# Attention scores: high parts of two banks made in the two row halves of the array, every second key block stored with its parts swapped

## The edit

A run of two banks that is at least 896 columns wide (512 + 384) is "paired": the first product of its two banks uses the high parts alone, 64 rows of the array each, rows 0 to 63 for an even block of 512 keys and rows 64 to 127 for an odd one. The low*low product is left out in these runs. The mixed products stay as they were, in all 128 rows. To bring the high part of odd key blocks to partitions 64 to 127, those blocks are loaded with the parts swapped, and the two query tiles swap roles for them. The keys beyond the first block are loaded in three pieces of two transfers each, where it was one piece of two transfers.

```diff
@@ -278,8 +278,9 @@
             sp.dma_start(tile[part].bitcast(F32), head_rows(mid[name], h, 0, tokens)).then_inc(sem, 16)
 
 
-def load_keys(sp, mid, h, tokens, dst, sem):
+def load_keys(sp, mid, h, tokens, dst, sem, swapped=False):
     for part, name in ((slice(0, DH), "qk_hi"), (slice(DH, P), "qk_lo")):
+        part = slice(DH - part.start, DH - part.start + DH) if swapped else part
         sp.dma_start(dst[part].bitcast(F32), head_rows(mid[name], h, W, tokens)).then_inc(sem, 16)
 
 
@@ -825,6 +826,7 @@
 
     SPARE = RING - 1
     SPARE_FILLS = 2 * GROUP
+    BOTH_HALVES = 512 + 384
     WT = 4
     STAGES = 3
     CHUNKS = SEQ // 512 + HEADS
@@ -1053,7 +1055,8 @@
                 load_keys(sp, mid, h, slice(0, TB), k_first[h % 2], k_first_in[h % 2])
 
             def load_rest_k(h):
-                load_keys(sp, mid, h, slice(TB, SEQ), k_rest, k_rest_in)
+                for n in range(1, SEQ // TB):
+                    load_keys(sp, mid, h, slice(n * TB, (n + 1) * TB), k_rest[:, :, (n - 1) * TB:n * TB], k_rest_in, n % 2 == 1)
 
             def load_v(h):
                 src = mid["v"][:, h * P:(h + 1) * P].rearrange("(t p) n -> p t n", p=P)
@@ -1455,15 +1458,25 @@
                         pe.wait_ge(exp_made, freed[s, m, n])
                     if (s, m, n) == first_spare[s // STEPS]:
                         pe.wait_ge(fill_read, filled(s // STEPS, SPARE_FILLS - 1))
+                    pieces = []
                     for k in range(key, key + width, 512):
                         wide = min(512, key + width - k)
                         at = bank * 512 + k - key
+                        keys = k_rest[:, m, k - TB:k - TB + wide] if k >= TB else k_first[s // STEPS % 2][:, m, 0:wide]
+                        alike, crossed = (q_lh, q_hl) if k // TB % 2 else (q_hl, q_lh)
+                        pieces.append((k, wide, at, keys, alike[b][:, m, q], crossed[b][:, m, q]))
+                    paired = width >= BOTH_HALVES
+                    if paired:
+                        for k, wide, at, keys, alike, _ in pieces:
+                            high = slice(DH, P) if k // TB % 2 else slice(0, DH)
+                            pe.matmul(ring[:, at:at + wide], alike[high], keys[high], start=True, stop=False)
+                    for k, wide, at, keys, alike, crossed in pieces:
                         dst = ring[:, at:at + wide]
-                        keys = k_rest[:, m, k - TB:k - TB + wide] if k >= TB else k_first[s // STEPS % 2][:, m, 0:wide]
-                        pe.matmul(dst, q_hl[b][:, m, q], keys, start=True, stop=False)
+                        if not paired:
+                            pe.matmul(dst, alike, keys, start=True, stop=False)
                         if k + wide == (j + 1) * P:
                             pe.matmul(ring[0:P // 2, at + wide - P // 2:at + wide], mask_rows[:], mask_keys[:], start=False, stop=False, skip_group_check=True)
-                        last = pe.matmul(dst, q_lh[b][:, m, q], keys, start=False, stop=True)
+                        last = pe.matmul(dst, crossed, keys, start=False, stop=True)
                     last.then_inc(scored, 1)
 
             def open_slot(slot):
@@ -1567,7 +1580,7 @@
                     if j == 0:
                         pe.wait_ge(k_first_in[h % 2], 32 * (h // 2 + 1))
                     if j == GROUP:
-                        pe.wait_ge(k_rest_in, 32 * (h + 1))
+                        pe.wait_ge(k_rest_in, 32 * (SEQ // TB - 1) * (h + 1))
                         if h == 0:
                             pe.wait_ge(v_tail_in, 16)
                     if j % GROUP == 0:
```

## What the kernel has to compute

```python
s = jnp.einsum('bhqd,bhkd->bhqk', q_blk, k).astype(jnp.float32)
p = jax.nn.softmax(jnp.where(mask, s, -jnp.inf), axis=-1)
...
w = p[:, :, 0] - lam * p[:, :, 1]
return jnp.einsum('bhqk,bhkv->bhqv', w.astype(v.dtype), v)
```

## Baseline

| what | value |
|---|---|
| time, median of 3 executions | 2685.09 us (2684.67 to 2687.54) |
| span of the profiled execution | 2683.9 us |
| TensorE matmul busy | 2567.6 us, 96% of the span |
| TensorE weight load busy | 2149.0 us, 80% |
| VectorE busy | 1563.1 us, 58% |
| ScalarE busy | 1143.0 us, 43% |
| mean granted TensorE clock | 0.983 of full speed |
| first score of the mixer, last exponential | 663.4 us, 1191.8 us |

### Its profile

One profiled execution on the slowest core, in us unless ns is written; L12 is line 12 of the kernel. 1 busy time (PEld: TensorE's weight loads), 2 busy tenths in 40 slices (PEclk: granted clock), 3 DMA queues, 4 the chain that ended last, 5 costly groups with the idle time before them and its releaser, 6 DMA issues. The chain is left out here.

```text
span 2683.9 us, 39239 instructions
## 1 busy us (share of the span) xinstructions
PE 2567.6 (96%) x15720; PEld 2149.0 (80%) x15720; DVE 1563.1 (58%) x1927; ACT 1143.0 (43%) x1917; POOL 900.0 (34%) x601
## 2 busy tenths in 40 slices
PE   7999999999898989888999999999999999999999
PEld 6888888887787878786877888887888887888887
DVE  5434344332777777675567666668666656356753
ACT  4434334332468777775564222224222223322221
POOL 4001100000515151404546654554555452237300
PEclk9999999999899999898999999999999999999999
DMA  4755565474544443217784333336334335777763
GB/s 157 265 173 190 197 209 187 137 254 132 134 103 116 107 125 98 76 50 245 231 294 153 103 105 99 106 102 196 106 102 118 89 104 185 261 258 276 243 203 130
DMA packets 343909, 430.79 MB, mean 161 GB/s; under 512 B 19248, under 2 KB 212784, under 8 KB 341040
## 3 DMA queue, kind: packets, MB, share of 16 engines
q1 hardware_dynamic: 343728, 428.29, 50.7%
HBM read 301.87 MB, written 129.50 MB: 161 GB/s over the span
## 5 line engine op out<-in xcount | busy, mean ns | idle before, releaser
L629 DVE TENSOR_TENSOR proj_w_lo<-proj_w_raw,proj_w_hi 128x2048 fp32r<-128x2048 f32 x56 | 130.2, 2324 | 230.4 <-ACT proj_w_hi L529 230.4
L791 PE MATMUL proj_prod<-proj_w_hi,proj_h_lo 128*128 128x512 f32 x640 | 250.3, 391 | 0.0
L1897 ACT ACTIVATE feed_a_hi<-lend_shared 128x1024 fp32r<-128x1024 f32 (+1 forms) x78 | 93.8, 1203 | 286.8 <-PE feed_v_bank L2201 142.0
L1195 ACT ACTIVATE att_expo<-att_ring,att_neg_max 128x1024 f32<-128x1024 f32 (+4 forms) x192 | 165.1, 863 | 100.1 <-DVE att_neg_max L1316 64.9
L2199 PE MATMUL feed_y_bank<-feed_b_hi,feed_a_hi 128*128 128x512 f32 x416 | 165.6, 398 | 16.2 <-DVE feed_results L2054 10.2
L1897 ACT ACTIVATE feed_a_hi<-ahead_full 128x1024 fp32r<-128x1024 f32 (+1 forms) x78 | 93.5, 1202 | 186.0 <-PE feed_y_bank L2201 137.1
L2201 PE MATMUL feed_y_bank<-feed_b_hi,feed_a_lo 128*128 128x512 f32 x416 | 164.1, 395 | 0.0
L2199 PE MATMUL feed_v_bank<-feed_b_hi,feed_a_hi 128*128 128x512 f32 x416 | 162.9, 391 | 0.2
L2201 PE MATMUL feed_v_bank<-feed_b_hi,feed_a_lo 128*128 128x512 f32 x416 | 162.0, 389 | 0.0
L2200 PE MATMUL feed_v_bank<-feed_b_lo,feed_a_hi 128*128 128x512 f32 x416 | 161.8, 389 | 0.0
L2018 DVE TENSOR_TENSOR feed_a_lo<-lend_shared,feed_a_hi 128x1024 fp32r<-128x1024 f32 (+1 forms) x78 | 144.5, 1852 | 26.8 <-ACT feed_a_hi L1897 26.8
(11 more groups left out here) (337 smaller groups left out, 7326.7 us busy)
## 6 DMA issues: line engine op xcount, KB each, us to landing
proj_w_raw<-in_w_in_dram SPq DMA_DIRECT2D x56, 1024.0 KB, 6.5
lend_shared<-in_w_gate_dram SPq DMA_DIRECT2D x88, 256.0 KB, 4.0
ahead_full<-in_w_up_dram SPq DMA_DIRECT2D x88, 256.0 KB, 4.0
ff<-ahead_results SPq DMA_DIRECT2D x88, 256.0 KB, 2.5
ff<-ahead_ff_sum SPq DMA_DIRECT2D x66, 256.0 KB, 3.2
operands<-ahead_results SPq DMA_DIRECT2D x48, 256.0 KB, 3.1
lend_lent<-ff SPq DMA_DIRECT2D x28, 384.0 KB, 3.2
down_f_raw<-ff SPq DMA_DIRECT2D x28, 384.0 KB, 3.2
```

The lines of the kernel that those rows point to most:

```text
L629: nc.vector.tensor_tensor(w_lo[n % 2][:], w_raw[n % 2][:], w_hi[n % 2][:].bitcast(F32), ALU.subtract).then_inc(w_lo_made, 1)
L791: last = pe.matmul(prod[t][:], lo[:, s, tile], wh[:, k, :], start=False, stop=stop)
L1195: nc.scalar.activation(expo[b][:, m, key:key + width], ring[:, bank * 512:bank * 512 + width], ACT.Exp, bias=neg_max[:, b, m:m + 1], accum ...
L1897: nc.scalar.activation(a_hi[:, first:end], full[g % 2][:, first:end], ACT.Copy).then_inc(a_hi_made, 1)
```

## Timing with the edit

About level: a run takes 0.39% more time than it did.

The changed kernel takes 2696.14 us (median of 6 executions, 2692.7 to 2699.81) where the kernel before, run beside it, takes 2684.88 us: 11.3 us more, a ratio of 1.0039 (95% interval 1.0026 to 1.0051). It is slower, and outside the stated range of 2662 to 2689 us.

The account below looks back on a forecast made before the run. The prediction took TensorE as the limit in the long steps: 20 us of its time saved by 92 paired runs, 65% or 13 us arriving after waits and exposed weight loads, giving 2672 us, 8 times in 10 between 2662 and 2689 us.

Parts of the forecast that it names:

- A paired run loses one slot of 0.23 us of its four: TensorE, paired score runs: if two products in opposite row halves run at once, one 0.23 us slot of four goes.
- Changing between whole-array and half-array products may expose a weight load: TensorE, paired runs: changing product kind may expose a weight load, up to 0.08 us each run, 7 us in all.
- the 20 us that the pairs were to save: TensorE time saved: 76 runs x 0.23 us plus 16 runs of 896 columns x about 0.17 us, 20 us.
- The stretches of the long steps are bound by TensorE: Long steps: TensorE busy 37.60 to 40.00 of 40 us; with waits and weight loads, 65% of 20 us arrives, 13 us.
- The strongest way to a slower time: Paired runs: halves don't overlap, two exposed 0.08 us loads each, 15 us more, 2700 us; slower had chance 0.15.
- The keys loaded in three pieces cost nothing: Key load in three pieces: it has several short steps to land in and should cost nothing.

## Review

### Why the prediction was wrong

The forecast was 2672 us, 13 us faster than before, and the kernel takes 2696.14 us, 11.3 us more than the 2684.88 us measured beside it.

**The main cause: two changes between whole-array and half-array products in each paired run cost 0.20 us each, and the overlap gives back only 0.24 us.** The cost of one change is read where the changed kernel's instructions were put in the order half product, whole (mixed) product, half, whole: the starts within a run lay 0.43 us apart, against 0.23 us between products of one kind. That is 2 x 0.20 - 0.24 = 0.16 us more of TensorE in each of 92 runs, 15 us, of which 11.3 us arrive in the time. The same prices tell the other kernels: with four changes in a run and no overlap they give 4 x 0.20 x 92 = 74 us and 76.0 us were measured; with both halves in the same rows, two changes and no overlap, 2 x 0.20 x 92 = 37 us and 26.9 us were measured. The sums of TensorE time seem to come through in full in the first of these and to about three quarters in the other two (11.3 of 15, 26.9 of 37).

Why the share differs was not tried. The granted clock seems to have a part in it, and then the match of 74 and 76 is in part luck. With four changes in a run, all four executions had a mean granted clock of 0.977 or 0.978; 17 executions of the kernel before had 0.981 to 0.987, with a median of 0.985, and among these a clock lower by 0.001 went with about 1.7 us more time (a line through the 17). As an estimate from that line, 0.007 of clock is some 12 of the 76.0 us. Why the clock was lower is not shown. It doesn't explain the main result: with no run paired the kernel had the same median clock as the changed one, 0.9825, and took 2685.51 us, 10.6 us less than the changed kernel.

- *A paired run loses one slot of 0.23 us of its four, if the halves run at once.* Right. Both start at 760.92 us in the trace, and with both in the same rows the stretch from the first half product to the next whole one grew from 0.42 to 0.66 us, by 0.24 us. Undoing the overlap cost 15.6 us of the time (26.9 us over the kernel before, against 11.3). The Trainium skill, "TensorE: Matmul & The Clock Gate", Part 3, "The mechanism", says that products in different row groups overlap with starts about 4 ns apart; the trace agrees, 0.00 to 0.01 us.
- *Changing between whole-array and half-array products may expose a weight load, up to 0.08 us a run, 7 us in all.* This is the step that failed. The term was taken from a start that followed another kind of whole-array product (0.31 against 0.23 us), a place where the row split does not change. Where it does, the load of the new kind doesn't run ahead under the products of the old kind: the queue of loads sat idle for 0.23 to 0.25 us behind each of the 92 pairs, and the load began with its own product. The first product of the new kind starts 0.09 us late (0.32 against 0.23 us) and the second another 0.11 us (0.34 against 0.23 us), about what a load takes where loads follow one another (0.11 us apart). That is 0.20 us at each of two changes, 0.40 us a run and 37 us of TensorE in all: five times the term, and more than the 20 us that the pairs were to save. The Trainium skill, "TensorEngine Tiling (Array Packing)", Tiling Modes, "Key Properties", states it: "Changing tiling mode (not just tile) drains the TensorE". The trace agrees, and the runs put 0.20 us on the change from 128 to 64 rows or back.
- *The stretches of the long steps are bound by TensorE, so about 65% of a saving there arrives.* The binding was right, and it worked against the change: 11.3 of 15 us of extra TensorE time arrived, about 75%. What share of a saving would arrive was not tried, as nothing was saved.
- *The strongest way to a slower time: the halves don't overlap and each run pays two exposed loads, 2700 us.* Its time was near by luck. The halves overlapped, and what it took for two loads of 0.08 us was two changes of 0.20 us: 2 x 0.08 and 2 x 0.20 - 0.24 both come to 0.16 us a run.
- *The keys loaded in three pieces cost nothing.* Right: with the pieces and the swapped blocks kept and no run paired the kernel took 2685.51 us against 2683.74 (ratio 1.0005, 0.9993 to 1.0016).

### What to carry to other kernels

Price row packing by the number of times that the row split changes, not by the products that vanish: here one change costs 0.20 us, nearly a whole product of 512 columns (0.23 us), so a group of half products pays only if it saves clearly more than its two changes, 0.40 us, between its entry and its exit. By these prices one overlapped pair, which saves 0.24 us, loses, and two pairs behind one entry, 0.48 us, would just gain; that was not tried. And look at the weight loads' idle time in the trace, not only at TensorE's busy share, which counted these gaps as work.

### What the runs showed of the hardware that was not expected

A change in the number of weight columns costs far less than a change of the row split. Both kernels multiply the mask with 64 columns of weights in 128 rows between whole products. The kernel before, with no change of the split nearby, then the changed one, second paired run of a step (start us, duration us, instruction):

```profile
773.54 0.33 PE L1463 MATMUL att_ring<-att_k_rest,att_q_hl 128*128 128x384 f32 x1
773.72 0.19 PE L1465 MATMUL att_ring<-early_mask_keys,early_mask_rows 128*64 128x64 f32 x1
773.75 0.42 PE L1466 MATMUL att_ring<-att_k_rest,att_q_lh 128*128 128x384 f32 x1
774.01 0.27 PE L1491 MATMUL att_out<-lend_lent,att_wt 128*128 128x128 f32 x1
```

```profile
773.17 0.39 PE L1479 MATMUL att_ring<-att_k_rest,att_q_hl 128*128 128x512 f32 x1
773.49 0.49 PE L1472 MATMUL att_ring<-att_k_rest,att_q_hl 64*128 64x512 f32 x1
773.50 0.43 PE L1472 MATMUL att_ring<-att_k_rest,att_q_lh 64*128 64x384 f32 x1
773.91 0.50 PE L1479 MATMUL att_ring<-att_k_rest,att_q_lh 128*128 128x512 f32 x1
774.25 0.19 PE L1478 MATMUL att_ring<-early_mask_keys,early_mask_rows 128*64 128x64 f32 x1
774.28 0.42 PE L1479 MATMUL att_ring<-att_k_rest,att_q_hl 128*128 128x384 f32 x1
774.54 0.27 PE L1504 MATMUL att_out<-lend_lent,att_wt 128*128 128x128 f32 x1
```

In both, the next whole product starts 0.03 us after the mask's, and the one behind it 0.26 us later, where a product of 384 columns otherwise takes 0.18 us (773.54 to 773.72). So the mask's product and what follows from it cost 0.11 us together. The 0.08 us of it behind the mask are as much as the kernel before pays where a score product follows short products of 128 columns (0.31 against 0.23 us), with no change in the number of weight columns at all, so what the change of columns itself costs is 0.11 us at most. The change to 64 rows at 773.49 stands 0.32 us behind the product before it, and the way back takes another 0.42 us.

It was also not expected that half products in the same rows load ahead under each other. With both halves of a pair in rows 0 to 63, the second one's load begins at 760.98 us, 0.11 us behind the start of the first one (760.87) and 0.23 us ahead of its own product. So it is the change of the split that keeps a load from running ahead, not that its rows are in use.
